# Context preparation regrouped over three engines, an even order of heavy slabs, and window copies issued by ScalarE

### What does this kernel compute?

```python
def mixer_sample(h, cache_k, cache_v, cache_logf, page_table, win_k, win_v, ...):
    q_f, k_f, v_f, log_f, q_d, k_d, v_d = project_in(h, w_in, b_forget)
    o_fox = fox_sample(q_f, k_f, v_f, log_f, cache_k, cache_v, cache_logf, page_table)
    k_alls = [concat([win_k[g], k_d[:, :, g]], axis=1) for g in range(3)]
    v_alls = [concat([win_v[g], v_d[:, :, g]], axis=1) for g in range(3)]
    o_dil = dilated_sample(q_d, k_alls, v_alls, buf_lens, rel_bias_table)
    y = merge_out(h, o_fox, o_dil, w_gate, b_gate, w_o_fox, w_o_dil, w_out)
    for g in range(3):                      # the windows, moved on by the new rows, are outputs
        win_rows += [k_alls[g][:, -buf_lens[g]:], v_alls[g][:, -buf_lens[g]:]]
    return y, (k_f, v_f, log_f), win_rows
# layer: x = x + rmsnorm(mixer(rmsnorm(x)));  x = x + rmsnorm(swiglu(rmsnorm(x)))
# FoX needs, for each page, the sum of the log-forget values of all later pages.
```

### What does the change do?

The sums of squares of the context rows go from GpSimd and 32 wide matmuls to ScalarE squares, a VectorE reduction and 2 matmuls after slab 2. GpSimd multiplies by the norm's weights before the scale is known, and the scaling and `h_ctx_lo` are shared between VectorE and GpSimd. The class rows are copied out of the normalised context (its order within a band changes for that), so `x_cls` is no longer loaded. All this stands ahead of the slab loops of ScalarE and VectorE. The bias rows are computed four chunks at a time in four row groups of one bank, the sum over later pages takes 4 steps of doubling distance rather than 15, and the masks are loaded after slab 3 apart from the constants. Three panels move from `EARLY` to `LIGHT`, and the mixed stage has 2 heavy slabs in every 6 from slab 16 on. The 22 copies are issued by ScalarE, one about every third slab from slab 10 on. Not shown: places in SBUF, semaphores, and the bias table of the second group for the new order of the class rows.

```diff
+REL_ROUNDS = -(-len(REL_CHUNKS) // 4)
+HALVES = (slice(0, KT // 2), slice(KT // 2, KT))
...
 
-EARLY = [("fq", 0), ("fq", 1), ("dq", 0), ("dk", 1), ("dk", 2), ("dv", 1), ("dv", 2)]
-LIGHT = [("dq", 1), ("dq", 2)] + [("gate", j) for j in range(8)]
+EARLY = [("fq", 0), ("fq", 1), ("dk", 1), ("dv", 1)]
+LIGHT = [("dq", 0), ("dk", 2), ("dv", 2), ("dq", 1), ("dq", 2)] + [("gate", j) for j in range(8)]
...
 MIX = {0: "LLLL", 2: "LLHLLH", 3: "LHLHLLH"}
-HEAVY_SLABS = (3, 3, 3, 3, 2, 3, 2, 3, 2, 0)
+HEAVY_SLABS = (2, 2, 2, 2, 2, 2, 2, 2, 2, 2, 2, 2, 0)
...
+COPY_AT = {10 + n * (S_Y - 20) // len(COPIES): n for n in range(len(COPIES))}
...
-    for n in range(len(REL_CHUNKS)):
-        JOBS[3 + n // 2].append(("rel", n))
-    JOBS[8].append(("lfp", 0))
-    JOBS[9].append(("lfa", 0))
-    JOBS[END["dv", 2]].append(("lf", 0))
-    JOBS[END["dv", 2] + 1].append(("lft", 0))
+    for n in range(REL_ROUNDS):
+        JOBS[3 + n].append(("rel", n))
+    JOBS[6].append(("lfp", 0))
+    JOBS[8].append(("lfa", 0))
+    JOBS[END["dv", 1]].append(("lf", 0))
+    JOBS[END["dv", 1] + 1].append(("lft", 0))
...
                 if s == 2:
                     sp.dma_start(x_ctx[:].rearrange("p k t -> p (k t)"), I["x_ctx"]).then_inc(xc_ld, 16)
-                    sp.dma_start(x_cls[:].rearrange("p k t -> p (k t)"), I["x_cls"]).then_inc(xc_ld, 16)
-                if s == END["dv", 2] + 8:
+                if s == 4:
+                    sp.dma_start(cst[:, C_LOW:], I["consts"][:, C_LOW:]).then_inc(mask_ld, 16)
+                if s == END["dv", 1] + 8:
 
...
-            pool.wait_ge(xc_ld, 32)
-            pool.tensor_tensor(sq_ctx[:], x_ctx[:], x_ctx[:], ALU.mult).then_inc(sqc_ok, 1)
-            pool.tensor_tensor(sq_cls[:], x_cls[:], x_cls[:], ALU.mult).then_inc(sqc_ok, 1)
...
-            def copy_window(n):
-
-                g, x, r0, r1 = COPIES[n]
-                split = lambda a: a.rearrange("r n -> (r n)").rearrange("(a f) -> a f", a=32)
-                pool.dma_start(split(O[f"win{g + 1}_{x}"][r0:r1]), split(I[f"win{g + 1}_{x}"][DT + r0:DT + r1])).then_inc(win_out, 16)
...
-            halves = (slice(0, KT // 2), slice(KT // 2, KT))
+
             half = [P, KT // 2, XC]
+            pool.wait_ge(g_ld, 16)
+            for n, k in enumerate(HALVES):
+                pool.wait_ge(sqc_ok, n + 1)
+                pool.tensor_tensor(x_ctx[:, k], x_ctx[:, k], gcols[:, 0, k].unsqueeze(2).broadcast_to(half), ALU.mult).then_inc(xg_ok, 1)
+            pool.wait_ge(sq_ok, 1)
+            load_unit(0, 0)
+            load_unit(0, 1)
             pool.wait_ge(rsc_ok, 1)
-            pool.wait_ge(g_ld, 16)
-            for n, k in enumerate(halves):
-                link(pool.tensor_tensor(x_ctx[:, k], x_ctx[:, k], rs_ctx[:].unsqueeze(1).broadcast_to(half), ALU.mult))
-                pool.tensor_tensor(x_ctx[:, k], x_ctx[:, k], gcols[:, 0, k].unsqueeze(2).broadcast_to(half), ALU.mult).then_inc(nrmc_ok, 1)
-                if n == 0:
-                    load_unit(0, 0)
-                    load_unit(0, 1)
-
-            for n in (len(REL_CHUNKS) - 2, len(REL_CHUNKS) - 1):
+            pool.wait_ge(xg_ok, 2)
+            k = HALVES[1]
+            pool.tensor_tensor(x_ctx[:, k], x_ctx[:, k], rs_ctx[:].unsqueeze(1).broadcast_to(half), ALU.mult).then_inc(nrmc_p, 1)
+            k = HALVES[0]
+            pool.wait_ge(hctx_hi_ok, 1)
+            pool.wait_ge(hcls_ok, 1)
+            pool.tensor_tensor(h_ctx_lo[:, k], x_ctx[:, k], h_ctx_hi[:, k].bitcast(F32), ALU.subtract).then_inc(hctx_ok, 1)
+
+            for n in (REL_ROUNDS - 2, REL_ROUNDS - 1):
                 b = "AB"[n % 2]
                 pool.wait_ge(free[b], ORD[b, ("rel", n)] + 1)
             for g in range(NG):
                 pool.dma_start(rel_d[:, SEG0[g][0]:SEG0[g][0] + sum(SEG[g])], rel[g][:]).then_inc(rel_st, 16)
-            for n, k in enumerate(halves):
-                pool.wait_ge(hctx_hi_ok, n + 1)
-                pool.tensor_tensor(h_ctx_lo[:, k], x_ctx[:, k], h_ctx_hi[:, k].bitcast(F32), ALU.subtract).then_inc(hctx_ok, 1)
             pool.wait_ge(rel_st, 16 * NG)
 
...
                 load_unit(0, n)
-                if n >= 6:
-                    copy_window(n - 6)
             for g in range(NG):
...
                         pool.dma_start(rows[:, SEQ + CLS:PC], shifted(at, [[1, OWN], [1, OWN]])).then_inc(pb_ld, 16)
             for n in range(12, NPG + 2):
                 load_unit(0, n)
-                copy_window(n - 6)
...
-                copy_window(n - 6)
             for n in range(NU):
                 load_unit(1, n)
-                if NU - 6 + n < len(COPIES):
-                    copy_window(NU - 6 + n)
 
...
+                for j, (g, c, width) in enumerate(REL_CHUNKS[4 * n:4 * n + 4]):
+                    ins = mm(ps[OWN * j:OWN * j + HG, B_A + n % 2, 0:width], tables[:, HG * g:HG * g + HG], picks[:, c:c + width],
+                             start=True, stop=True, skip_group_check=True)
+                ins.then_inc(full[b], 1)
 
...
-                mm(ps[0:OWN, B_A, 0:P], ones[:, 0:OWN], lfs[:, 1].rearrange("p h n -> p (h n)"), start=True, stop=True).then_inc(full["A"], 1)
+                mm(ps[0:OWN, B_A, 0:P].rearrange("p (h n) -> p h n", h=HF), ones[:, 0:OWN], suffix[:, 0, :, 0:NPG],
+                   start=True, stop=True).then_inc(full["A"], 1)
 
...
                 slab(s)
-                if s == 3:
-
-                    pe.wait_ge(sqc_ok, 1)
-                    for k in range(KT):
-                        ins = mm(ps[:, B_O, 0:XC], ones, sq_ctx[:, k, :], start=k == 0, stop=k == KT - 1)
-                    ins.then_inc(ssc_mm, 1)
-                    pe.wait_ge(sqc_ok, 2)
-                    for k in range(KT):
-                        ins = mm(ps[:, B_S, 0:CLS], ones, sq_cls[:, k, :], start=k == 0, stop=k == KT - 1)
+                if s == 2:
+
+                    pe.wait_ge(sumc_ok, 2)
+                    for n in range(2):
+                        ins = mm(ps[:, B_O, 0:XC], ones, sums_ctx[:, n, :], start=n == 0, stop=n == 1)
                     ins.then_inc(ssc_mm, 1)
...
+            act.activation(col(M_SP), col(M_EPS), ACT.Sqrt)
             act.wait_ge(ss_mm, 1)
             act.activation(rs[:, 0:N], ps[:, B_S, 0:N], ACT.Sqrt, bias=col(M_EPS), scale=1.0 / DM).then_inc(root_ok, 1)
 
+            def copy_window(n):
+
+                g, x, r0, r1 = COPIES[n]
+                split = lambda a: a.rearrange("r n -> (r n)").rearrange("(a f) -> a f", a=32)
+                act.dma_start(split(O[f"win{g + 1}_{x}"][r0:r1]), split(I[f"win{g + 1}_{x}"][DT + r0:DT + r1])).then_inc(win_out, 16)
+
             def prompt_rows():
+                act.wait_ge(xc_ld, 16)
+                for k in HALVES:
+                    act.activation(sq_ctx[:, k], x_ctx[:, k], ACT.Square).then_inc(sqc_ok, 1)
                 act.wait_ge(ssc_mm, 1)
                 act.activation(rs_ctx[:], ps[:, B_O, 0:XC], ACT.Sqrt, bias=col(M_EPS), scale=1.0 / DM).then_inc(rootc_ok, 1)
-                act.wait_ge(ssc_mm, 2)
-                act.activation(rs[:, N:XA], ps[:, B_S, 0:CLS], ACT.Sqrt, bias=col(M_EPS), scale=1.0 / DM).then_inc(rootc_ok, 1)
+                for k, ready in zip(HALVES, (nrmc_d, nrmc_p)):
+                    act.wait_ge(ready, 1)
+                    copy(h_ctx_hi[:, k], x_ctx[:, k]).then_inc(hctx_hi_ok, 1)
                 act.wait_ge(wf_ld, 32)
                 copy(wf2[:, :, 0:8], wf[:]).then_inc(wf_h, 1)
 
-            def prompt_hi(n):
-                k = slice(KT // 2 * n, KT // 2 * (n + 1))
-                act.wait_ge(nrmc_ok, n + 1)
-                copy(h_ctx_hi[:, k], x_ctx[:, k]).then_inc(hctx_hi_ok, 1)
-
             def rel_rows(n):
-                g, c, width = REL_CHUNKS[n]
                 b = "AB"[n % 2]
                 act.wait_ge(full[b], ORD[b, ("rel", n)] + 1)
-                c -= SEG0[g][0]
-                copy(rel[g][:, c:c + width], ps[0:HG, B_A + n % 2, 0:width]).then_inc(free[b], 1)
+                for j, (g, c, width) in enumerate(REL_CHUNKS[4 * n:4 * n + 4]):
+                    c -= SEG0[g][0]
+                    ins = copy(rel[g][:, c:c + width], ps[OWN * j:OWN * j + HG, B_A + n % 2, 0:width])
+                ins.then_inc(free[b], 1)
 
...
             ahead = 0
             for s in range(SLABS + 1):
                 while ahead < min(s + 2, SLABS - 1):
                     ahead += 1
                     split(ahead)
-                if s == 4:
-                    prompt_rows()
+                if s in COPY_AT:
+                    copy_window(COPY_AT[s])
                 if s in (S_UP, SLABS):
 
                     act.activation(misc[0:N, M_SP:M_SP + 1], misc[0:N, M_EPS:M_EPS + 1], ACT.Sqrt)
-                if s in (10, 12):
-                    prompt_hi((s - 10) // 2)
                 for kind, n in (JOBS[s - 1] if s else []) + PRE[s]:
                     if kind in work_of:
...
             def prompt_rows():
+                dve.memset(lfx[:], 0.0)
```

(109 more changed lines are left out.)

1 line of the change is left out of this document (removed).

### What does the profiler show before the change?

One profiled execution on the slowest core, in us unless ns is written; L12 is line 12 of the kernel. 1 busy time (PEld: TensorE's weight loads), 2 busy tenths in 40 slices (PEclk: granted clock), 3 DMA queues, 4 the chain that ended last, 5 costly groups with the idle time before them and its releaser, 6 DMA issues.

```text
span 1016.6 us, 10595 instructions; the slowest of 8 cores (998.8 to 1016.6 us)
## 1 busy us (share of the span) xinstructions
PE 766.4 (75%) x4544; PEld 355.1 (35%) x4544; DVE 200.3 (20%) x302; ACT 164.7 (16%) x266; POOL 138.2 (14%) x154
## 2 busy tenths in 40 slices
PE   2869999979999799899966658666666666666664
PEld 0413336766876476566411112111111111111110
DVE  2271114323243232212111021111111111000001
ACT  0121113222232122212220121001001001000010
POOL 2582113110071102110031000000000000000000
PEclk9888788878999688788995999999999999999999
DMA  9987999999789999898896999999999999999995
GB/s 278 316 288 208 289 291 295 275 269 278 262 271 265 276 277 315 261 319 278 275 336 218 336 344 344 334 345 336 345 338 343 342 328 351 341 335 341 342 346 202
DMA packets 47617, 308.33 MB, mean 303 GB/s; under 512 B 7055, under 2 KB 7167, under 8 KB 14639
## 3 DMA queue, kind: packets, MB, share of 16 engines
q1 hardware_dynamic: 38708, 271.92, 81.4%
q0 software_dynamic: 8864, 35.75, 12.5%
HBM read 305.85 MB, written 12.71 MB: 313 GB/s over the span
## 4 chain that ended last, share of the span: by engine, by line
DMA 54%; PE 34%; ACT 1%; SPq 1%; DVE 1%; issue 1%; DVEq 0%; ACTq 0%
DMA raw<-in_w 49%; PE ps L841 13%; PE ps L826 5%; PE ps L827 4%; PE ps L828 4%; DMA kv<-in_win_k 4%; PE ps L850 2%; PE ps L1036 1%; PE ps L940 1%; DMA kv<-in_cache_fox_v,idx 1%; SPq L592 1%; PE ps L944 1%; PE ps L958 1%; PE ps L955 1%; ACT gates L1373 0%
## 5 line engine op out<-in xcount | busy, mean ns | idle before, releaser
L841 PE MATMUL ps<-raw,m_st 128*40 128x512 f32 x832 | 202.2, 608 | 111.5 <-DMA raw<-in_w 110.6
L841 PE MATMUL ps<-raw,h_own 128*40 128x512 f32 x544 | 153.9, 692 | 14.6 <-DMA raw<-in_w 14.6
L841 PEld LDWEIGHTS ps<-raw,m_st 128*40 128x40 f32 x832 | 45.8, 117 | 256.9 <-DMA raw<-in_w 134.9
L841 PE MATMUL ps<-raw,hid_st 128*40 128x512 f32 x352 | 84.3, 599 | 50.4 <-DMA raw<-in_w 47.4
L826 PE MATMUL ps<-h_ctx_hi,hi 128*128 128x264 f32 x384 | 119.1, 310 | 0.0
L827 PE MATMUL ps<-h_ctx_lo,hi 128*128 128x264 f32 x384 | 116.3, 303 | 0.0
L828 PE MATMUL ps<-h_ctx_hi,lo 128*128 128x264 f32 x384 | 116.2, 303 | 0.0
L826 PEld LDWEIGHTS ps<-h_ctx_hi,hi 128*128 128x128 f32 x384 | 81.7, 213 | 7.6 <-issue 6.4
L827 PEld LDWEIGHTS ps<-h_ctx_lo,hi 128*128 128x128 f32 x384 | 81.9, 213 | 0.0
L828 PEld LDWEIGHTS ps<-h_ctx_hi,lo 128*128 128x128 f32 x384 | 81.6, 212 | 0.0
L1443 DVE TENSOR_TENSOR lo<-raw,hi 128x1024 fp32r<-128x1024 f32 x48 | 56.8, 1222 | 106.2 <-ACT hi L1169 106.1
(11 more groups left out here) (286 smaller groups left out, 609.2 us busy)
## 6 DMA issues: line engine op xcount, KB each, us to landing
raw<-in_w SPq DMA_DIRECT2D x252, 1024.0 KB, 32.1
out_win_k<-in_win_k POOLq DMA_DIRECT2D x8, 510.0 KB, 14.9
out_win_v<-in_win_v POOLq DMA_DIRECT2D x8, 510.0 KB, 14.4
kv<-in_win_k POOLq DMA_DIRECT2D x6, 512.0 KB, 18.0
kv<-in_win_v POOLq DMA_DIRECT2D x6, 512.0 KB, 9.3
x_ctx<-in_x_ctx SPq DMA_DIRECT2D x1, 2112.0 KB, 20.4
out_win_k<-in_win_k POOLq DMA_DIRECT2D x2, 504.0 KB, 24.2
out_win_v<-in_win_v POOLq DMA_DIRECT2D x2, 504.0 KB, 23.1
```

What stands on the lines that cost most here:

```text
L841: ins = mm(ps[LO * i:LO * i + N, b_, :], st[:, k, :], w[:, 2 * u + i, :], start=k < k0 + 2, stop=k >= k1 - 2)
```

### How fast was the old version?

| | us |
|---|---|
| median of 3 runs (lowest to highest) | 1014.9 (1011.27 to 1018.49) |
| profiled execution, its time | 1018.42 |
| its span, slowest core (core 7) | 1016.6 |
| spans of the 8 cores | 998.8 to 1016.6 |
| busy TensorE / VectorE / ScalarE / GpSimd | 766.4 / 200.3 / 164.7 / 138.2 |
| moved by DMA | 308.33 MB, mean 303 GB/s |

### What was predicted before the run?

TensorE and the DMA engines were taken as almost equally full until the late weight stream, so only an earlier end of the first stage saves: 7 + 7 + 1.5 + 12 + 3, about 30 us off 1014.9, giving 985 us, range 962 to 1010.

### Did it help?

Change in run time: -1.0%.

| | kernel before | changed kernel |
|---|---|---|
| median of six runs each, us | 1015.4 | 1008.1 |
| ratio to the kernel before, 95% interval | | 0.9899 [0.9857, 0.9942] |
| span of the profiled execution, slowest core, us | 1016.6 (core 7) | 1002.2 (core 2) |

The change makes the kernel faster by 1.0% (0.6 to 1.4%), about 10 us. Some 30 us were forecast. In three of the six runs of the changed kernel the cores of one die had a lower granted clock than the others and the run was longer (1009.8 to 1017.7 us, the other three 1000.5 to 1006.4); every ratio and interval here leaves such runs out, while medians are of all runs.

A forecast was written before the change was run, and what follows sets the result against it.

The forecast's parts named there:

- TensorE and DMA about equally full before the late stream: Between 150 and 500 us TensorE is busy 325.9 of 350 us, DMA share 0.92; from about 550 us only weights stream.
- 7 us from the page sums: In the window from 75 to 100 us, four VectorE steps replace 15 dependent ones TensorE waits for, worth about 7 us.
- 14 us less work on TensorE, half of it worth time: Sums of squares and bias rows shrink to perhaps 4 us; half is hidden behind early loads, so 7 us counted.
- 12 us from the even order: Mixed stage: heavy slabs from slab 18, one in three, cut TensorE's 24.1 us without work by about half.
- 3 us from the copies: Copies keep their bytes but no longer stand in GpSimd's queue ahead of key loads: some 3 us.
- 1.5 us for the 0.5 MB of x_cls: The 0.5 MB of x_cls is not loaded, saving 1.5 us at 340 GB/s.
- The cap: DMA engines idle 42 us (8%) of the first 525 us, which caps the saving, as bytes hardly change.
- The strongest way to the other side: ScalarE blocks issuing 22 copies, 2 us each on the path: 44 us cost, near 1030 us; slower by over 1%, chance 0.10.

### Why was the prediction wrong?

**Main cause.** The change is faster by 1.0% (0.9899 [0.9857, 0.9942]), because the 22 window copies are issued early and evenly; which engine issues them makes no difference that shows, and the new preparation adds its part beside them. With everything new but the copies back on GpSimd the kernel took 0.9985 [0.9957, 1.0013] of the time before. With ScalarE issuing them at the times at which GpSimd had done so, it took 0.9972 [0.9946, 0.9997]. With SyncE issuing them at about the new times, in the weights' own queue, it took 0.9864 [0.9829, 0.9899]. The new times alone, put into the kernel before, gave 0.9937 [0.9917, 0.9958], some 6 us. Beside the new times the new preparation adds about as much again: with the old order of slabs and the new times the kernel took 995.3 us with the new preparation and 1001.5 us with the old one. At the old times preparation and order together brought nothing that could be measured. The even order of slabs brought nothing that was seen.

**How it works.** A weight load needs one of six buffers, and where TensorE is full it gives them back slowly, so the weight queue stands still: from 50 to 150 us SyncE spent about 80 of the 100 us waiting for TensorE, with the copies on GpSimd (80.5 us) as in the changed kernel (77.5 us). A copy from DRAM to DRAM needs no buffer. On GpSimd it stood in program order between key loads, which do wait for buffers, so in the kernel before none came before 116 us and eight came within 50 us from 298 us on. In the changed kernel they come from 63 us on, one about every third slab, and six of them fall between 50 and 150 us. There the DMA share is 0.89 to 0.95 on the eight cores, against 0.79 to 0.83 with everything new but the copies on GpSimd and 0.82 to 0.85 with ScalarE issuing at GpSimd's times. Of the 2.2 MB that the changed kernel moves more in that stretch than with the copies on GpSimd (27.3 against 25.0 MB), about 1.4 MB are copies (3.0 against about 1.5). That they run in the weight queue's pauses is the reading that fits these numbers; no run shows it copy by copy. That the copies are worth placing is shown by leaving them out: 952.8 to 974.1 us against 1008.8.

**Step by step.**

- *TensorE and DMA about equally full before the late stream; only an earlier end of the first stage counts.* Held. The late stream ran at 341 GB/s against 340, so the saving arose before it.
- *7 us from the page sums.* The wait of 9.6 us went, and the chain of sums takes 1.2 us instead of 8.2. But the new preparation put TensorE behind ScalarE and VectorE elsewhere (6.8 us for the copies of the bias rows, 4.3 us for the sums of squares), and the dip in the DMA share only moved from 75 to 100 us (0.64) to 50 to 75 us (0.79). This replacement was missed. The 7 us were not measured by themselves; page sums, less work on TensorE and the unloaded x_cls were forecast at 15.5 us together, and the whole new preparation was worth some 6 us with the new times of the copies (1001.5 to 995.3 us).
- *14 us less work on TensorE, half of it worth time.* The size was about right: the sums of squares (7.4 us and 3.7 us for the class rows) and the bias rows (6.8 us) went from 17.9 to 6.0 us, 12 us less. That TensorE was busy just 14.1 us less in the first 525 us (444.3 against 458.4) is partly chance, as the granted clocks differed (0.87 and 0.85). What the saving was said to bring by itself did not come: with preparation and order new and the copies on GpSimd the ratio was 0.9985, 1.5 us. When the jobs that make TensorE wait between 45 and 56 us were also put later, the DMA share rose to 0.95 at 50 to 75 us and fell to 0.77 at 100 to 150 us on the slowest core, and the time was 0.9874 [0.9837, 0.9911], not apart from the changed kernel.
- *12 us from the even order.* This is the step that failed most: the order was to halve the time in which TensorE has no work and so end the stage earlier. With the old order and all else new the kernel took 0.9879 [0.9831, 0.9926], no longer than with the new one (0.9899). TensorE's time without work in the mixed stage was to fall from 24.1 us to about 12; it rose to 38.0 us of 350.
- *3 us from the copies, as key loads no longer stand behind them.* Under-sized, and for a reason that cannot be the whole one. The new times of the copies are worth 0.6% alone (6 us of 1008) and 0.9 points beside the rest (0.9985 to 0.9899). TensorE's waits for the keys of the windows did fall, from 7.3 to 4.0 us, which is about the 3 us; but its waits for the paged values rose from 4.3 to 12.4 us, and with ScalarE issuing at GpSimd's times, where the copies had left GpSimd's queue as well, most of the gain was lost (0.9972). What the prediction left out is that the times at which the copies run matter by themselves.
- *1.5 us for the 0.5 MB of x_cls.* Not measured by itself; it lies within the interval of the kernel with the copies on GpSimd.
- *The cap: 42 us without DMA work in the first 525 us.* The share rose from 0.92 to 0.94, so about a quarter of it was used (8% to 6% of 525 us is some 10 us, about the measured gain).
- *The strongest way to the other side, ScalarE blocked for 2 us by each copy.* Not seen. An issue took 0.517 us in the median.

The error common to the terms was to add savings on TensorE, in a stage where both TensorE (326 of 350 us) and the DMA engines (share 0.92) were nearly full, as if each reached the end, and to read the one change in the DMA engines' schedule as a side effect.

The Trainium skill, page "DMA: Bandwidth & Descriptors", section "Issuing engines are not separate DMA queues", says that transfers run on the same 16 DMA engines whichever engine starts them, so that a second issuer saves only the issuing engine's time. The runs agree: at about the same even times the copies gave 0.9864 by SyncE and 0.9899 by ScalarE, at GpSimd's times 0.9985 by GpSimd and 0.9972 by ScalarE, with overlapping intervals in either pair.

**What stays open.** Why the new preparation brought some 6 us with the new times of the copies and nothing that could be measured without them. The run with the copies on GpSimd had the new order of slabs too, so it could also be that the preparation gains there and the new order costs as much; preparation alone, with the old order and the copies on GpSimd, was not tried. The changed kernel itself was timed beside a kernel before of 1015.4 us, the experiments beside one of about 1008 us, so small differences between the two are not to be read. How much of the copies' gain comes from the early start and how much from the even spacing was not tried apart.

### What carries over to other kernels?

Transfers that need no buffer belong in the stretches where the buffered stream stands still, so issue them by the clock of the main loop and not in the program order of an engine that waits for buffers itself. In this stage, with TensorE busy 326 of 350 us and the DMA share at 0.92, savings on TensorE were not to be added up as time; forecast such a stage from the share that the other resource still has free, and ask what fills it. When a change bundles several parts, put each back alone, and also try the one that matters on its own: here the part named last in the list gave some 6 us alone, and without it the rest gave nothing that could be measured.

### What did the runs show of the hardware?

The 22 copies move 10.91 MB, and their packets took a different share of the 16 DMA engines from kernel to kernel. Their queue in the changed kernel, and then in the one with ScalarE at GpSimd's times (packets, MB, share of 16 engines):

```profile
q10 hardware_dynamic: 704, 10.91, 3.4%
```

```profile
q10 hardware_dynamic: 704, 10.91, 4.3%
```

That is 34 us of a span of 1002.2 us against 43 us of 1000.4. It is no measure of what bad times cost: the shares of all queues add up to 95.0% in the first and 94.3% in the second, and other kernels with even times show 3.5 to 3.8% for the copies.

An issue of such a copy took ScalarE 0.517 us and GpSimd 0.522 us in the median.
